# Two block sums moved behind a weight slice at the turn to gate/up, and the last token tile's addition moved ahead of a scaling

## The chip, the cores and the metric

The kernel runs on one core of one Trainium2 chip. The metric is the device time of one execution in microseconds (us). The engines named below are TensorE (PE in the profile, with its weight loads as PEld), VectorE (DVE), ScalarE (ACT), GpSimd (POOL) and SyncE (SP), which issues the DMA transfers.

## What is computed

One decoder layer for 1024 tokens of width 1024, all in float32: a mixer of three head groups, then a gated feed-forward block, each behind a normalisation, with another normalisation ahead of the residual addition. The parts that the change touches are the last two lines:

```python
x = x + rms_norm(mix @ w_out[l], ln_attn_post[l])
h = rms_norm(x, ln_ffn_pre[l])
f = (jax.nn.silu(h @ ffn_w_gate[l]) * (h @ ffn_w_up[l])) @ ffn_w_down[l]
x = x + rms_norm(f, ln_ffn_post[l])
```

## The kernel before, in words

Each float32 factor is split into a high part (a cast, on ScalarE) and a low part (source minus high part, on VectorE), and TensorE adds up three products, high by high, high by low and low by high. Feed-forward products are formed by a seven-product block scheme (P1 to P7 for gate/up, one set for each of 22 units of 128 columns; D1 to D7 for the down projection) in place of eight, so block sums of the hidden state and of the weights are needed as well.

`QT` holds the hidden state, transposed. `headH`/`headL` and `b22H`/`b22L` are the high and low parts of its plain blocks; `topH`/`topL` are those of its block sums. For each of the four pairs of token tiles `j`, `sums(j, parts)` forms four sums on VectorE, 128x512 each, in this order: part 0 is b12, part 1 is b22, part 2 is b11 and b21. Each one counts the semaphore `top_sum` up by one. `SUMS_AT[j]` says what count each of the four sums of pair `j` has brought about, and by it ScalarE knows when it may cut: `top_cut(i)` (line 2082) makes the high part of entry `i` of this table,

```python
TOP_PARTS = ((0, "hi"), (0, "lo"), (1, "hi"), (1, "lo"), (2, "t2"), (3, "t2"), (2, "lo"), (3, "lo"), (2, "t4"), (3, "t4"))
```

and `top_rest(i)` (line 2334) the low part on VectorE, counting `top_done`. A "lo" entry needs b11, a "t4" entry needs b21. P6, P7, P5 and P4 are the products that read `topH`/`topL`; they want `top_done` at 6, 8, 8 and 10.

The weights of product number `s` are cut by `cut_hi(s)` (ScalarE, line 2102) and `cut_lo(s)` (VectorE, line 2339) into one of eight slots `f_W`. Products 0 to 7 are P1 and P2 of units 0 to 3; 8 is P6, 9 is P7, 10 is P5 of unit 0, 11 is P2 of unit 4, and so on. A product is 12 matmuls of 128x512, and begins when `lo_done` says that its slice is cut. P5 adds into the bank of PSUM in which P6 stands, so it also waits for `u2_done`, which ScalarE's `snap_second` (line 2115) gives once it has copied P6's result out. `snap_second` of unit 0 waits in turn for `top_done` at 10.

The order of each engine is written out by hand. At the turn ScalarE's reads `top_cut(6), top_cut(7), snap_first(2), cut_hi(9), top_cut(8), top_cut(9)`, then, in the loop over products, `cut_hi(10)` to `cut_hi(13)` and `snap_second(0)`. VectorE's reads `cut_lo(8), sums(2, (2,)), sums(3, (2,)), top_rest(6), top_rest(7), cut_lo(9), top_rest(8), top_rest(9)`, then `cut_lo(10)`.

At the end, the last four products (D3 of the last round, one for each pair of token tiles 4 to 7) are added to what stands in `QT` by `add_out` (VectorE, line 2372). ScalarE then squares the result (line 2654) and takes the mean (line 2685), GpSimd takes the power -1/2 (line 2694), and VectorE multiplies by the gain (`gain_late`, lines 2667 and 2664), and scales and adds the residual (`norm`, line 2710, which waits for its `gain_late`; for tile 7 `norm_half`, line 2719, in two halves). SyncE stores each finished tile.

Of the kernel before, what the change touches and what calls it, by code (L numbers as in the profile page):

```python
# [25 lines left out]
NT = S // P  # L26
# [1651 lines left out]
def out_and_ffn(nc, core, x, x1, w_gate, w_up, w_pairs, act_pairs, keep, mem, fin):  # L1678
# [91 lines left out]
            return tensor[:, k, j * P:(j + 1) * P]  # L1770
        return tensor[:, k, :].rearrange("p k (h q) -> p k h q", h=2)[:, :, :, j * P:(j + 1) * P]

    SUMS_AT = ((1, 2, 3, 4), (5, 6, 7, 8), (9, 10, 13, 14), (11, 12, 15, 16))
    TOP_NEEDS = {"hi": 3, "lo": 2, "t2": 1, "t4": 3}

    room = lambda n: QT[:, n // 2, (n % 2) * HALF:(n % 2 + 1) * HALF]
# [266 lines left out]
    def act_program(act):  # L2043
# [34 lines left out]
        def top_cut(i):  # L2078
            j, what = TOP_PARTS[i]
            act.wait_ge(y_done, NT)  # L2080
            act.wait_ge(top_sum, SUMS_AT[j][TOP_NEEDS[what]])
            act.copy(top_part(topH, j, what), top_part(QT, j, what)).then_inc(top_hi, 1)
# [149 lines left out]
    def dve_program(dve):  # L2232
# [35 lines left out]
        def sums(j, parts):  # L2268


            at_ = lambda k0, h: QT[:, k0:k0 + 4, h * HALF + j * P:h * HALF + (j + 1) * P]
            b11, b12, b21, b22 = at_(0, 0), at_(0, 1), at_(4, 0), at_(4, 1)
            if 0 in parts:
                dve.wait_ge(raw_done, TILE.index(j + 4) + 1)
                dve.wait_ge(head_done, j + 1)
                dve.tensor_tensor(b12, b12, b11, ALU.subtract).then_inc(top_sum, 1)
            if 1 in parts:
                dve.wait_ge(top_sum, SUMS_AT[j][0])
                dve.wait_ge(b22_done, j + 1)
                dve.tensor_tensor(b22, b22, b12, ALU.subtract).then_inc(top_sum, 1)  # L2280
            if 2 in parts:
                dve.wait_ge(top_sum, SUMS_AT[j][1])
                dve.tensor_tensor(b11, b22, b11, ALU.subtract).then_inc(top_sum, 1)
                dve.tensor_tensor(b21, b21, b22, ALU.subtract).then_inc(top_sum, 1)

        def first_weight_sums():
# [44 lines left out]
        def top_rest(i):  # L2331
            j, what = TOP_PARTS[i]
            dve.wait_ge(top_hi, i + 1)
            dve.tensor_tensor(top_part(topL, j, what), top_part(QT, j, what), top_part(topH, j, what).bitcast(F32),
                              ALU.subtract).then_inc(top_done, 1)

        def cut_lo(s):
            dve.wait_ge(hi_done, s + 1)
            dve.tensor_tensor(slot_part(s, 1), source(s), slot_part(s, 0).bitcast(F32), ALU.subtract).then_inc(lo_done, 1)  # L2339
# [40 lines left out]
        for t in range(NT - 1):  # L2380
            mean(0, t)
            residual(t)
            if t:
                hidden_cut(t - 1)
            mean(1, t)
            if t + 2 < NT:
                mix_lo(t + 2)
            normalise(t)
            if t == NT - 2:
                cut_lo(0)  # L2390
                cut_lo(1)
            if t in (4, 6):
                sums(t // 2 - 2, (0, 1, 2))
            if t == NT - 3:
                first_weight_sums()
        t = NT - 1
# [27 lines left out]
        top_rest(6)  # L2424
        top_rest(7)
        cut_lo(9)
        top_rest(8)
        top_rest(9)

        for s in range(NS):  # L2430
# [26 lines left out]
            if paired(s) and u == LAST_ROUND:  # L2457
                n = s - place["D5", LAST_ROUND, 0]
                if n == 0:
                    fin.first_means(dve)  # L2460
                elif 1 <= n < 4:
                    fin.norm(dve, n - 1)
                elif n >= 4:
                    if n == 4:
                        fin.half_means(dve)
                    if n < 7:
                        fin.norm(dve, n - 1)
                        fin.gain_late(dve, n)
        fin.norm(dve, NT - 2)
        wait_taken(dve, *seq[NS - 1])  # L2470
        fin.gain_late(dve, NT - 1)
# [405 lines left out]
```

## Time and profile before

| | before |
|---|---|
| median of 3 runs | 1224.7 us (1224.31 to 1227.16) |
| the profiled execution | 1224.95 us |
| its span, first to last instruction | 1223.1 us |
| TensorE busy | 1205.3 us, 99% of the span |
| VectorE busy | 860.3 us, 70% |
| ScalarE busy | 609.1 us, 50% |
| GpSimd busy | 180.0 us, 15% |
| mean granted TensorE clock | 0.998 |

Busy shares are averages over the whole span. Matmuls are pipelined, so a TensorE that is busy 99% of the time is one that hardly ever waits; the share does not say that it is at its peak. The profiled execution took 1.85 us more than its span.

### The profile page before, as it was taken

The page shows a single profiled execution, that of the slowest core. Times are in us where ns is not written, and L with a number is a line of the kernel's source. Part 1 is how long each engine was busy: PE and PEld are TensorE (multiplying, and loading weights), DVE is VectorE, ACT ScalarE, POOL GpSimd, SP SyncE. Part 2 cuts the span into 40 slices and gives each one's busy share as a digit, 9 for nine tenths or more (in the row PEclk, how much of TensorE's full clock was granted, in tenths as well). Part 3 has the DMA queues.
Part 4 walks back from the last instruction along what each step waited for, and adds up shares of the span by engine and source line. Part 5 has one row for each costly group of instructions (what it writes and reads, how often), then busy time and mean ns, then how long its engine had stood idle before and what let it go on. Part 6 is the DMA issues. An engine that isn't in the chain of part 4 may idle for free.

```text
span 1223.1 us, 18751 instructions
## 1 busy us (share of the span) xinstructions
PE 1205.3 (99%) x6586; PEld 1036.8 (85%) x6586; DVE 860.3 (70%) x1638; ACT 609.1 (50%) x1172; POOL 180.0 (15%) x153
## 2 busy tenths in 40 slices
PE   9999999999999999999999999999999999999997
PEld 7899788888999999888888888888888888888886
DVE  6423797968779765547966765756657568887888
ACT  5442787757677755434743333333333345544443
POOL 5230211111100000111001112201122021000014
PEclk9999999999999999999999999999999999999999
DMA  7303511137733000323213323133231356643443
GB/s 246 123 1 122 121 43 45 40 108 174 177 105 100 24 19 18 103 87 121 87 44 112 129 86 121 66 115 129 87 129 60 139 198 225 240 161 115 153 175 138
DMA packets 66834, 137.13 MB, mean 112 GB/s; under 512 B 8552, under 2 KB 27248, under 8 KB 66741
## 3 DMA queue, kind: packets, MB, share of 16 engines
q1 hardware_dynamic: 66596, 135.67, 34.7%
q8 instruction: 53, 0.87, 0.3%
q14 instruction: 41, 0.33, 0.1%
q10 hardware_dynamic: 144, 0.26, 0.1%
HBM read 90.52 MB, written 28.60 MB: 97 GB/s over the span
## 4 chain that ended last, share of the span: by engine, by line
PE 79%; DVE 9%; issue 4%; ACT 4%; DMA 3%; SPq 1%; POOL 0%; DVEq 0%; POOLq 0%; ACTq 0%
PE ps L2548 32%; PE ps L2578 14%; PE ps L1134 8%; PE ps L2492 4%; PE ps L1114 4%; PE ps L978 4%; PE ps L997 3%; PE ps L923 2%; PE ps L1079 2%; PE ps L1087 2%; PE ps L1012 1%; DVE ring L1515 1%; DMA m_qs<-m_qn 1%; PE ps L1145 1%; DVE m_rows_sb L1522 1%
## 5 line engine op out<-in xcount | busy, mean ns | idle before, releaser
L2548 PE MATMUL ps<-f_topH,f_W 128*128 128x512 f32 x704 | 220.7, 389 | 0.8 <-DVE f_W L2339 0.8
L2548 PEld LDWEIGHTS ps<-f_topH,f_W 128*128 128x128 f32 x704 | 132.1, 188 | 28.7 <-DVE f_W L2339 1.3
L2339 DVE TENSOR_TENSOR f_W<-f_scr,f_W 128x512 fp32r<-128x512 f32 (+1 forms) x128 | 89.8, 704 | 86.9 <-ACT f_W L2102 86.8
L2548 PE MATMUL ps<-f_topL,f_W 128*128 128x512 f32 x352 | 136.9, 389 | 0.0
L1134 PE MATMUL ps<-V,m_tw 128*128 128x66 f32 (+1 forms) x1056 | 127.8, 272 | 0.1
L2578 PE MATMUL ps<-f_headH,f_W 128*128 128x512 f32 x408 | 127.4, 389 | 0.5 <-DVE QT L2372 0.5
L1134 PEld LDWEIGHTS ps<-V,m_tw 128*128 128x128 f32 x1056 | 125.2, 192 | 2.6 <-DVE m_mix_n L1565 1.3
L2548 PE MATMUL ps<-f_headH,f_W 128*128 128x512 f32 x352 | 114.7, 390 | 0.0
L2102 ACT CAST f_W<-f_scr 128x512 fp32r<-128x512 f32 (+1 forms) x128 | 77.6, 610 | 30.0 <-PE ps L2578 15.7
L2578 PEld LDWEIGHTS ps<-f_headH,f_W 128*128 128x128 f32 x408 | 76.6, 188 | 16.7 <-issue 0.9
L2339 DVE TENSOR_TENSOR f_W<-ring,f_W 128x512 fp32r<-128x512 f32 x60 | 59.6, 1006 | 33.4 <-ACT f_W L2102 33.3
L2578 PE MATMUL ps<-f_headL,f_W 128*128 128x512 f32 x204 | 79.4, 389 | 0.0
L2548 PEld LDWEIGHTS ps<-f_topL,f_W 128*128 128x128 f32 x352 | 66.1, 188 | 13.7
L2548 PEld LDWEIGHTS ps<-f_headH,f_W 128*128 128x128 f32 x352 | 66.1, 188 | 13.7
L1320 ACT COPY m_tw<-ps 128x512 f32<-128x512 f32 (+1 forms) x104 | 57.7, 570 | 34.5 <-PE ps L1134 22.5
L2548 PE MATMUL ps<-f_headL,f_W 128*128 128x512 f32 x176 | 68.5, 389 | 0.0
L2578 PE MATMUL ps<-f_b22H,f_W 128*128 128x512 f32 x208 | 65.2, 389 | 0.0
L2492 PE MATMUL ps<-o_w,o_mH 128*128 128x512 f32 x224 | 60.5, 392 | 0.0
L997 PE MATMUL ps<-m_hH,m_wH 128*128 128x512 f32 x144 | 59.4, 413 | 0.7 <-ACT QT L1217 0.7
L2548 PE MATMUL ps<-f_b22H,f_W 128*128 128x512 f32 x176 | 57.7, 389 | 0.0
L2372 DVE TENSOR_TENSOR QT<-ps,QT 128x512 f32<-128x512 f32 x68 | 46.7, 686 | 15.7 <-PE ps L2578 15.7
L997 PE MATMUL ps<-m_hH,m_wL 128*128 128x512 f32 x144 | 56.6, 393 | 0.0
(283 smaller groups left out, 2644.0 us busy)
## 6 DMA issues: line engine op xcount, KB each, us to landing
act_pairs<-QT SPq DMA_DIRECT2D x77, 256.0 KB, 4.2
m_qs<-m_qn SPq DMA_DIRECT2D x128, 128.0 KB, 2.4
ring<-in_ffn_w_up SPq DMA_DIRECT2D x22, 512.0 KB, 3.7
f_stage<-act_pairs SPq DMA_DIRECT2D x40, 256.0 KB, 3.5
ring<-in_ffn_w_gate SPq DMA_DIRECT2D x19, 512.0 KB, 4.5
f_scr<-act_pairs SPq DMA_DIRECT2D x37, 256.0 KB, 3.3
ring<-in_ffn_w_down SPq DMA_DIRECT2D x11, 512.0 KB, 5.4
f_pair_up<-in_ffn_w_down SPq DMA_DIRECT2D x11, 512.0 KB, 6.8
```

The costliest lines, as they stand in the source:

```text
L923: return pe.matmul(ps[:, h, :], w[:, k % W_ITEMS, (h // 2) * P:(h // 2 + 1) * P], a[:, k, half_cols(h)], start=first, stop=last)
L978: ins = pe.matmul(ps[:, b + a, 0:VW_HALF], h[:, k, tok], wv[:, w, k, a * VW_HALF:(a + 1) * VW_HALF], start=(k == 0 and h is hH and w == 0) ...
L997: ins = pe.matmul(ps[:, bank, :], w[:, n % W_ITEMS, cols], a[:, k, hf * HALF:(hf + 1) * HALF], start=(k == 0 and w is wH and a is hH), sto ...
L1114: ins = pe.transpose(ps[:, bank, i * P:(i + 1) * P], rows, ident[:])
L1134: ins = pe.matmul(ps[:, SUMS, wide * i:wide * (i + 1)], tw[:, t % W_SLOTS, P * i:P * i + P], v, start=(kb == 0 and i == 0), stop=(kb == jo ...
L1320: act.copy(out, src).then_inc(kept_by["act"], 1)
L2102: act.copy(slot_part(s, 0), source(s)).then_inc(hi_done, 1)
L2339: dve.tensor_tensor(slot_part(s, 1), source(s), slot_part(s, 0).bitcast(F32), ALU.subtract).then_inc(lo_done, 1)
L2372: dve.tensor_tensor(part, product_, part, ALU.add).then_inc(y_added, 1)
L2492: ins = pe.matmul(ps[:, 2 * (t % 2) + hf, :], m[:, t % 2, k, :], w[k][:, a, hf * HALF:(hf + 1) * HALF], start=(k == 0 and m is mH and a == ...
L2548: ins = pe.matmul(ps[:, bank, :], whole[:, w, cols], halves[h][:, k0 + k, col:col + HALF], start=(begins and k == 0 and w == 0 and h == 0) ...
L2578: ins = pe.matmul(ps[:, bank, :], whole[:, w, k * P:(k + 1) * P], block(n)[h], start=(begins and k == 0 and w == 0 and h == 0), stop=(k == ...
```

## The change

On VectorE, part 2 of `sums` is split: b11 stays part 2 and b21 becomes part 3. For pairs 0 and 1 the four sums keep their order. For pairs 2 and 3 both b11 stay where they were, and both b21 now come after `cut_lo(9)`, the low part of P7's slice. `SUMS_AT` follows the new counts. ScalarE's order is as it was. At the end, `gain_late(6)` moves from ahead of `add_out` of tile 7 to behind it.

```diff
-    SUMS_AT = ((1, 2, 3, 4), (5, 6, 7, 8), (9, 10, 13, 14), (11, 12, 15, 16))
+    SUMS_AT = ((1, 2, 3, 4), (5, 6, 7, 8), (9, 10, 13, 15), (11, 12, 14, 16))
...
             if 2 in parts:
                 dve.wait_ge(top_sum, SUMS_AT[j][1])
                 dve.tensor_tensor(b11, b22, b11, ALU.subtract).then_inc(top_sum, 1)
+            if 3 in parts:
                 dve.tensor_tensor(b21, b21, b22, ALU.subtract).then_inc(top_sum, 1)
...
             if t in (4, 6):
-                sums(t // 2 - 2, (0, 1, 2))
+                sums(t // 2 - 2, (0, 1, 2, 3))
...
         top_rest(6)
         top_rest(7)
         cut_lo(9)
+        sums(2, (3,))
+        sums(3, (3,))
         top_rest(8)
         top_rest(9)
...
-                    if n < 7:
+                    if n < 6:
                         fin.norm(dve, n - 1)
                         fin.gain_late(dve, n)
+                    elif n == 6:
+                        fin.norm(dve, n - 1)
+        fin.gain_late(dve, NT - 2)
         fin.norm(dve, NT - 2)
         wait_taken(dve, *seq[NS - 1])
         fin.gain_late(dve, NT - 1)
```

VectorE at the turn before, from `cut_lo(8)` (slot `f_W0`) to `cut_lo(10)` (slot `f_W2`); line 2283 is b11, line 2284 is b21, line 2334 is `top_rest`:

```order
L2339 TENSOR_TENSOR f_W0<-f_scr,f_W0 128x512
L2283 TENSOR_TENSOR QT<-QT 128x4x128
L2284 TENSOR_TENSOR QT<-QT 128x4x128
L2283 TENSOR_TENSOR QT<-QT 128x4x128
L2284 TENSOR_TENSOR QT<-QT 128x4x128
L2334 TENSOR_TENSOR f_topL<-QT,f_topH 128x8x128 x2
L2339 TENSOR_TENSOR f_W1<-f_scr,f_W1 128x512
L2334 TENSOR_TENSOR f_topL<-QT,f_topH 128x4x128 x2
L2339 TENSOR_TENSOR f_W2<-f_scr,f_W2 128x512
```

The same stretch of VectorE after the change, in which b21 is line 2285, `cut_lo` line 2340 and `top_rest` line 2335:

```order
L2340 TENSOR_TENSOR f_W0<-f_scr,f_W0 128x512
L2283 TENSOR_TENSOR QT<-QT 128x4x128 x2
L2335 TENSOR_TENSOR f_topL<-QT,f_topH 128x8x128 x2
L2340 TENSOR_TENSOR f_W1<-f_scr,f_W1 128x512
L2285 TENSOR_TENSOR QT<-QT 128x4x128 x2
L2335 TENSOR_TENSOR f_topL<-QT,f_topH 128x4x128 x2
L2340 TENSOR_TENSOR f_W2<-f_scr,f_W2 128x512
```

Two instructions have gone from ahead of slot `f_W1` (P7's slice) to behind it; nothing was added or dropped.

ScalarE over the same stretch, with the semaphores that each instruction waits for, reads alike before and after (slot `f_W1` is `cut_hi(9)`, `f_W2` is `cut_hi(10)`, line 2115 is `snap_second(0)`):

```order
L2082 CAST f_topH<-QT 128x8x128 [waits o_top_sum,o_y_done] x2
L2110 COPY f_p1b<-ps 128x512 [waits o_squares,f_prod_done]
L2102 CAST f_W1<-f_scr 128x512 [waits f_prod_done,f_s_done]
L2082 CAST f_topH<-QT 128x4x128 [waits o_top_sum,o_y_done] x2
L2102 CAST f_W2<-f_scr 128x512 [waits f_prod_done,f_s_done]
L2102 CAST f_W3<-ring 128x512 [waits f_prod_done,ffn_in0]
L2102 CAST f_W4<-f_scr 128x512 [waits f_prod_done,f_s_done]
L2102 CAST f_W5<-ring 128x512 [waits f_prod_done,ffn_in1]
L2115 COPY QT<-ps 128x512 [waits o_top_done,f_prod_done]
```

What moved there is only the count that the four casts of line 2082 wait for: the second of the first pair now waits for 14 in place of 15, and the first of the second pair for 15 in place of 14, which the b21 behind slot `f_W1` brings about.

VectorE at the end before, from `norm(5)` to the last `norm_half`, with the semaphores waited for:

```order
L2710 SCALAR_TENSOR_TENSOR e_xt_up<-QT,e_rs,e_xt_up 128x1024 [waits e_late_gained,e_x_in1,e_gained,e_rs_done]
L2667 TENSOR_TENSOR QT<-QT,e_last_gain 128x512 [waits e_squares,e_g_in]
L2372 TENSOR_TENSOR QT<-ps,QT 128x512 [waits f_y_added,f_prod_done]
L2710 SCALAR_TENSOR_TENSOR e_xt_sums<-QT,e_rs,e_xt_sums 128x1024 [waits e_late_gained,e_x_in2,e_gained,e_rs_done]
L2664 TENSOR_TENSOR e_gained_last<-QT,e_last_gain 128x512 [waits e_g_in,f_y_added]
L2719 SCALAR_TENSOR_TENSOR e_xt_sums<-QT,e_rs,e_xt_sums 128x512 [waits e_late_gained,e_x_in3,e_gained,e_rs_done]
```

And after:

```order
L2716 SCALAR_TENSOR_TENSOR e_xt_up<-QT,e_rs,e_xt_up 128x1024 [waits e_late_gained,e_x_in1,e_gained,e_rs_done]
L2373 TENSOR_TENSOR QT<-ps,QT 128x512 [waits f_y_added,f_prod_done]
L2673 TENSOR_TENSOR QT<-QT,e_last_gain 128x512 [waits e_squares,e_g_in]
L2716 SCALAR_TENSOR_TENSOR e_xt_sums<-QT,e_rs,e_xt_sums 128x1024 [waits e_late_gained,e_x_in2,e_gained,e_rs_done]
L2670 TENSOR_TENSOR e_gained_last<-QT,e_last_gain 128x512 [waits e_g_in,f_y_added]
L2725 SCALAR_TENSOR_TENSOR e_xt_sums<-QT,e_rs,e_xt_sums 128x512 [waits e_late_gained,e_x_in3,e_gained,e_rs_done]
```

The addition of tile 7 and the gain of tile 6 have changed places, so `norm(6)` now stands right behind the gain that it waits for.

## Rows read from the trace of the kernel before

**Rows 1.** The page: the span.

```profile
span 1223.1 us, 18751 instructions
```

**Rows 2.** Waits of TensorE over the whole span: waiter, awaited, us in total, times, longest.

```profile
PE ps L2578 <- DVE QT L2372: 0.5, 1, 0.5
```

**Rows 3.** Timeline of VectorE at the turn: start, us, line, operation, count.

```profile
605.38 0.68 DVE L2283 TENSOR_TENSOR QT<-QT 128x512 f32<-128x512 f32 x1
...
607.79 2.35 DVE L2334 TENSOR_TENSOR f_topL<-QT,f_topH 128x1024 fp32r<-128x1024 f32 x2
610.06 0.68 DVE L2339 TENSOR_TENSOR f_W<-f_scr,f_W 128x512 fp32r<-128x512 f32 x1
```

**Rows 4.** Timeline of ScalarE at the turn.

```profile
606.15 1.05 ACT L2082 CAST f_topH<-QT 128x1024 fp32r<-128x1024 f32 x1 [1.67 <-DVE QT L2283]
607.36 1.05 ACT L2082 CAST f_topH<-QT 128x1024 fp32r<-128x1024 f32 x1 [0.16 <-DVE QT L2283]
608.31 0.58 ACT L2110 COPY f_p1b<-ps 128x512 f32<-128x512 f32 x1
608.79 0.62 ACT L2102 CAST f_W<-f_scr 128x512 fp32r<-128x512 f32 x1
609.31 1.14 ACT L2082 CAST f_topH<-QT 128x512 fp32r<-128x512 f32 x2
...
612.44 0.58 ACT L2115 COPY QT<-ps 128x512 f32<-128x512 f32 x1
```

**Rows 5.** Timeline of TensorE's matmuls at the turn.

```profile
610.80 0.50 PE L2548 MATMUL ps<-f_topH,f_W 128*128 128x512 f32 x1 [0.85 <-DVE f_W L2339]
```

**Rows 6.** Timeline of TensorE's weight loads, P7's last to the next product's first.

```profile
613.22 0.41 PEld L2548 LDWEIGHTS ps<-f_topH,f_W 128*128 128x128 f32 x2
...
616.16 0.19 PEld L2548 LDWEIGHTS ps<-f_headH,f_W 128*128 128x128 f32 x1
```

**Rows 7.** Timeline of VectorE, sums of pair 1: the second waits for the first.

```profile
583.67 0.69 DVE L2280 TENSOR_TENSOR QT<-QT 128x512 f32<-128x512 f32 x1
584.39 0.69 DVE L2283 TENSOR_TENSOR QT<-QT 128x512 f32<-128x512 f32 x1
```

**Rows 8.** Busy time by stretch: PE, PEld, DVE, ACT, POOL, clock, DMA share, GB/s.

```profile
605.00:615.00 10.00, 9.15 (x40) 7.24 (x39) 9.87 (x15) 7.87 (x13) 0.00 (x0) 1.00 0.01 2
620.00:1060.00 440.00, 440.00 (x1943) 364.33 (x1942) 295.20 (x405) 164.15 (x306) 70.19 (x44) 1.00 0.37 128
1216.00:1219.00 3.00, 0.00 (x0) 0.00 (x0) 2.84 (x4) 1.02 (x3) 1.64 (x2) 1.00 0.43 175
1219.00:1223.10 4.10, 0.00 (x0) 0.00 (x0) 1.41 (x2) 0.00 (x0) 0.24 (x1) 0.54 0.64 256
```

**Rows 9.** Timeline of VectorE in the last round and at the end.

```profile
1185.81 0.69 DVE L2372 TENSOR_TENSOR QT<-ps,QT 128x512 f32<-128x512 f32 x1 [0.82 <-PE ps L2578]
...
1215.76 0.68 DVE L2667 TENSOR_TENSOR QT<-QT,e_last_gain 128x512 f32<-128x512 f32 x1
1216.36 0.68 DVE L2372 TENSOR_TENSOR QT<-ps,QT 128x512 f32<-128x512 f32 x1
1216.96 1.27 DVE L2710 SCALAR_TENSOR_TENSOR e_xt_sums<-QT,e_rs,e_xt_sums 128x1024 f32<-128x1024 f32 x1
1218.16 0.68 DVE L2664 TENSOR_TENSOR e_gained_last<-QT,e_last_gain 128x512 f32<-128x512 f32 x1
1219.28 0.75 DVE L2719 SCALAR_TENSOR_TENSOR e_xt_sums<-QT,e_rs,e_xt_sums 128x512 f32<-128x512 f32 x1 [0.44 <-POOL e_rs L2694]
```

**Rows 10.** Timeline of TensorE at its end.

```profile
1215.30 0.39 PE L2578 MATMUL ps<-f_b22H,f_W 128*128 128x512 f32 x1
```

**Rows 11.** Timeline of ScalarE at the end.

```profile
1217.08 0.63 ACT L2654 ACTIVATE e_last_junk<-QT 128x512 f32<-128x512 f32 x1 [1.34 <-DVE QT L2372]
```

**Rows 12.** Timeline of GpSimd at the end.

```profile
1215.81 1.03 POOL L2694 TENSOR_TENSOR e_rs<-e_ms,o_mhalf 128x1 f32<-128x1 f32 x1 [1.36 <-ACT e_ms L2685]
1218.20 1.04 POOL L2694 TENSOR_TENSOR e_rs<-e_ms,o_mhalf 128x1 f32<-128x1 f32 x1 [1.36 <-ACT e_ms L2685]
```

## The prediction, made before the changed kernel ran

> **What bounds the kernel now.** I read the page first: the span is 1223.1 us [rows 1], and TensorE is busy for 99% of it (the table above). Then the busy times by stretch: from 620 to 1060 us TensorE shows no idle time at all, 1943 recorded matmuls without a gap, at a granted clock of 1.00 [rows 8]. So whatever delays TensorE at the turn, ahead of 620 us, delays everything behind it; the list of waits has one further wait of TensorE in the feed-forward part, 0.5 us on line 2578 [rows 2]. Then the timelines at the two places of the change.
>
> At the turn TensorE stands still once: P7 begins at 610.80 us after 0.85 us without a matmul, released by the low part of its slice on VectorE [rows 5]. That instruction ran from 610.06 for 0.68 us, so TensorE begins 0.06 us after its end [rows 3, 5]. VectorE works without a gap up to there, so what stands ahead of the slice sets the start of P7: b11 from 605.38, three more sums of the same kind, and two of the 1024-wide `top_rest` from 607.79 on [rows 3].
>
> After the turn the products follow one another. In rows 6, the second load of the pair that begins at 613.22 is P5's first (613.22 + 0.41 - 0.19 = 613.44), and the next product begins at 616.16: 2.72 us for an unhindered product. P7, which began after a wait at 610.80, took 2.64 us up to P5's first load [rows 5, 6]; after a wait the first loads stand a little closer together.
>
> At the end TensorE is done at 1215.69 (1215.30 + 0.39) [rows 10], and the last chain is: addition of tile 7 on VectorE at 1216.36, square on ScalarE at 1217.08, power on GpSimd at 1218.20 for 1.04 us, last scaling on VectorE at 1219.28, which waited 0.44 us for GpSimd [rows 9, 11, 12]. The hand-over from GpSimd to VectorE takes 0.04 us (1218.20 + 1.04 to 1219.28).
>
> **The turn, step by step.** The clock times are those of before; nothing ahead of 605.38 moves.
>
> *P7's slice.* ScalarE's first "lo" cut began at 606.15, 0.09 us after b11 of pair 2 ended (605.38 + 0.68 = 606.06) [rows 3, 4], and stays there, to 607.20. The second began at 607.36, after a wait of 0.16 us for the third sum [rows 4]. Now it needs only the second: sums follow each other by 0.60 us (as the two instructions at 1215.76 and 1216.36 do [rows 9]), so b11 of pair 3 ends at 606.66, and the cut begins as soon as ScalarE is free: 606.15 + 0.95 = 607.10, with 0.95 from the distance of such a cast to its follower, 607.36 to 608.31 [rows 4]. All that follows on ScalarE up to P7's high part is 0.26 us earlier; that one goes from 608.79 to 608.53 and ends at 609.15. VectorE is free at 606.58 now but must wait for the first cut: 607.20 + 0.04 = 607.24 in place of 607.79. Two `top_rest` take 2.27 us (607.79 to 610.06 [rows 3]), so the slice begins at 609.51 and ends at 610.19. P7 begins at 610.25: **0.55 us sooner**. The removal of 1.20 us of sums is worth less than half of that, since VectorE then waits for ScalarE.
>
> *What is late next.* The two b21 run at 610.11 and 610.71, to 610.79 and 611.39. ScalarE's next instructions are the two "t4" casts, which need them, and everything of ScalarE stands behind. Before, the casts ran at 609.31 and 609.83 (609.31 + 1.14 - 0.62) [rows 4]. Now the first begins at 610.79 + 0.09 = 610.88, the second at 611.39 + 0.09 = 611.48: 1.65 us late. Behind the second come four weight cuts and then the copy of P6's result, `snap_second(0)`, 2.61 us from the second cast to the copy (609.83 to 612.44 [rows 4]). No instruction waits for anything in that stretch, so the 1.65 us are handed on in full: the copy begins at 614.09 and ends at 614.67. Its other condition, the last `top_rest`, is met sooner: that one's cut ends at 611.48 + 0.62 = 612.10, and VectorE needs some 0.7 us from there. P5's own slice is not last either: its high part begins at 611.48 + 0.52 = 612.00 and ends at 612.62, its low part ends near 613.4.
>
> *P5.* Before, the copy ended at 613.02 and P5's first load came at 613.44: a slack of 0.42 us, of which 0.06 is the hand-over. Now P7 lets P5 go at 610.25 + 2.64 = 612.89, and the copy lets it go at 614.67 + 0.06 = 614.73. P5 stands still for 1.84 us. The product after it begins at 614.73 + 2.64 = 617.37 in place of 616.16: **1.21 us later**, with the 0.55 us already inside. As TensorE has no idle time from 620 to 1060 us, nothing there takes this up. The wait of 0.5 us behind it [rows 2] hangs on VectorE and through it on earlier products, so I let it stand as it is; bound 0 to 0.5 us taken up.
>
> Bounds of the turn: the 0.55 us gained in full if P5 need not wait; 1.21 us and some 0.2 us more if the hand-overs between engines in this chain are each worse by a few hundredths.
>
> **The end, step by step.** In the last round VectorE's additions wait for TensorE (0.82 us at 1185.81 [rows 9]), so the whole end moves with TensorE, and I work in the times of before. The addition of tile 7 takes the place of the gain, at 1215.76, where TensorE is done since 1215.69 [rows 9, 10]. It ends 0.60 us sooner, and so does the power on GpSimd, since ScalarE and GpSimd were both free (ScalarE waited 1.34 us for the addition, GpSimd 1.36 us for ScalarE [rows 11, 12]): it would release the last scaling at 1218.68. But VectorE itself becomes the later one. The gain of tile 6 runs at 1216.36, and `norm(6)` right behind waits for its result: an instruction that waits for the one just ahead begins 0.72 us after it (583.67 to 584.39 [rows 7]) in place of 0.60. So `norm(6)` begins at 1217.08, 0.12 us late, the gain of tile 7 1.20 us later (1216.96 to 1218.16 [rows 9]), at 1218.28, and the last scaling, which waits for that gain, 0.72 us behind, at 1219.00 in place of 1219.28: **0.28 us sooner**. Bounds: 0.60 if the two waits on VectorE cost nothing; 0.12 us lost if the store of tile 6, which leaves that much later, sets the end.
>
> **The sum.** 1224.95 + 1.21 - 0.28 = **1225.9 us**, made against the profiled execution's own time, which is 1.85 us above its span and 0.25 us above the median of the three runs. All edits else (the counts, the split of `sums` for pairs 0 and 1) change no order and no instruction, and cost nothing.
>
> **Rivals.** *The gain stands.* If ScalarE's wait for b21 did not reach P5, TensorE would keep the 0.55 us: 1224.95 - 0.55 - 0.28 = 1224.1 us. For it: P4, the first reader of the "t4" parts, comes two products after P5. Against it: the copy of P6's result stands behind those casts on ScalarE, and had only 0.36 us to spare. That ScalarE does hold back work that could run shows before the change: the copy of a P1 result at 608.31 stood behind the wait of 0.16 us at 607.36, and behind one of 1.67 us at 606.15 [rows 4].
>
> *No effect at the turn.* If P7's slice is set by something else, or the later wait of 0.5 us and the transfers behind it take the delay up, only the end is left: 1224.95 - 0.28 = 1224.7 us. Against it: the slice's high part would be there at 609.15, before VectorE asks for it, and no gap from 620 to 1060 us can take anything up.
>
> *The clock falls.* Two stops close to each other, 0.3 and about 1.5 us without a matmul, could make the granted clock drop to its lower level, 1.2 GHz in place of 2.4; a product then takes 2.72 us more. One product so would give 1228.6 us, which is the edge of 0.3%, two 1231.3 us; it decides as soon as one whole product of 12 matmuls behind P5's wait runs at that level. Against it: the stretch from 605 to 615 us, with the stop of 0.85 us in it, shows 1.00, and so do the 3 us from 1216 on, in which no matmul runs at all; only the stretch behind those shows 0.54 [rows 8]. The Trainium skill (TensorE: Matmul & The Clock Gate, section "A second HAM failure mode: psum-queue depth-cycling") speaks for this rival: it tells of a kernel in which short idle times between groups of matmuls made the clock swing between its two levels. The trace does not agree so far: its one stop at this place left the clock at 1.00.
>
> **How the numbers follow.** The forecast gets 0.80, the gain that stands 0.09, no effect at the turn 0.08, the clock 0.03. The forecast's own bounds are 1225.1 (0.60 at the end, 0.5 us taken up) to 1226.5 (0.2 worse at the turn, 0.12 lost at the end). The runs shown lie from 0.6 us below the profiled execution to 2.2 above, their median 0.25 below, so I widen to 1224.3 to 1226.9. A measurement of this kernel can tell a change of about 0.3%, 3.7 us, from none. Only the clock goes beyond that: slower 0.03, faster 0.01 for what I have not thought of, the rest 0.96.
>
> **What would show it.** Right: P7 at about 610.25 with a stop of 0.3 us; ScalarE's "t4" casts with a wait for VectorE's b21, near 610.9 and 611.5; the copy of P6's result near 614.1; a stop of TensorE ahead of P5 of about 1.5 us (counted from the end of the matmul before), now put down to ScalarE; every later product some 1.2 us late; `norm(6)` 0.72 us behind its gain, and the last scaling without a wait for GpSimd. Wrong: P5 following P7 without a stop; a TensorE gap elsewhere that shrinks by as much; a granted clock below 1.00 behind 614 us; an end that comes no sooner behind TensorE's last matmul than the 7.4 us of before (1215.69 to 1223.1).

## The result, and the profile after

After the change the median is **1226.68 us** over 20 executions (1224.39 to 1230.03), against 1224.23 us over 20 of before. One of those 20, at 1332.48 us, is far from all others and does not enter the comparison. The ratio is **1.0017** (95% interval 1.0009 to 1.0025): slower by 1.1 to 3.1 us. That is inside the forecast range and inside 0.3%, but some 2 us where 1 was forecast.

The profiled execution of after happens to be its slowest, 1230.03 us. Its span (the page), and of TensorE's waits (the view of [rows 2]) the two that concern the change:

```profile
span 1228.2 us, 18751 instructions
```

```profile
PE ps L2554 <- ACT QT L2115: 1.5, 1, 1.5
...
PE ps L2554 <- DVE f_W L2340: 0.3, 1, 0.3
```

P7's wait for its slice has shrunk from 0.85 [rows 5] to 0.3 us, and a new wait of 1.5 us stands beside it: for ScalarE's copy of P6's result. The wait of 0.5 us on the line of the additions [rows 2] does not occur in this execution.

The span is 5.1 us longer than that of before, but most of that lies ahead of the change. P6's first weight load comes at 611.33 us after and came at 606.84 before: **4.49 us** late, in a stretch in which both programs are the same. So the clock times below are to be read less 4.49. Windows of after, columns as in [rows 8]:

```profile
609.49:619.49 10.00, 8.17 (x35) 6.15 (x34) 9.29 (x14) 7.12 (x12) 0.00 (x0) 1.00 0.00 0
620.00:1060.00 440.00, 440.00 (x1942) 364.30 (x1942) 298.73 (x410) 164.87 (x307) 70.18 (x44) 1.00 0.37 125
619.00:624.00 5.00, 4.70 (x21) 3.91 (x22) 4.83 (x9) 3.50 (x8) 0.00 (x0) 1.00 0.00 0
40.00:60.00 20.00, 19.91 (x112) 17.77 (x112) 6.59 (x13) 6.56 (x12) 1.67 (x1) 0.91 0.50 167
280.00:300.00 20.00, 17.75 (x111) 16.29 (x110) 12.53 (x48) 11.36 (x31) 2.31 (x3) 0.83 0.72 172
```

The first two rows answer to those of [rows 8], and the third goes on behind P5's wait: at the turn the clock is 1.00, and from 620 to 1060 us TensorE again has no idle time, so nothing gives back what the turn loses. The last two rows have a granted clock of 0.91 and 0.83, where the same windows of before have 1.00. The 4.49 us arose in the second of these stretches. Two instructions of ScalarE, first in before and then in after, show it:

```profile
289.42 0.20 ACT L1324 ACTIVATE m_esink<-m_esink 128x4 f32<-128x4 f32 x1 [0.43 <-DVE m_esink L1536]
297.07 0.91 ACT L1290 ACTIVATE m_rows_swa<-m_rows_swa,m_neg 128x256 f32<-128x256 f32 x2 [1.19 <-DVE m_neg L1499]
```

```profile
289.46 0.21 ACT L1324 ACTIVATE m_esink<-m_esink 128x4 f32<-128x4 f32 x1 [0.43 <-DVE m_esink L1536]
301.49 0.92 ACT L1290 ACTIVATE m_rows_swa<-m_rows_swa,m_neg 128x256 f32<-128x256 f32 x2 [2.16 <-DVE m_neg L1499]
```

After is 0.04 us late at the first and 4.42 at the second. Whatever the lower clock from 40 to 60 us cost had been taken up by then. A part of the 4.42 us, 1.2 us, is a longer wait of ScalarE for a transfer (2.46 us in place of 1.29); the rest arises where the clock is lower.

The turn after, VectorE (b11 is line 2283, `top_rest` 2335, the slice 2340, b21 2285):

```profile
609.87 1.28 DVE L2283 TENSOR_TENSOR QT<-QT 128x512 f32<-128x512 f32 x2
611.72 2.36 DVE L2335 TENSOR_TENSOR f_topL<-QT,f_topH 128x1024 fp32r<-128x1024 f32 x2 [0.57 <-ACT f_topH L2082]
614.00 0.68 DVE L2340 TENSOR_TENSOR f_W<-f_scr,f_W 128x512 fp32r<-128x512 f32 x1
614.60 1.28 DVE L2285 TENSOR_TENSOR QT<-QT 128x512 f32<-128x512 f32 x2
```

ScalarE over the same stretch: the "lo" casts, the "t4" casts, the copy of P6's result:

```profile
610.64 2.00 ACT L2082 CAST f_topH<-QT 128x1024 fp32r<-128x1024 f32 x2 [1.67 <-DVE QT L2283]
...
615.37 1.22 ACT L2082 CAST f_topH<-QT 128x512 fp32r<-128x512 f32 x2 [1.73 <-DVE QT L2285]
...
618.58 0.57 ACT L2115 COPY QT<-ps 128x512 f32<-128x512 f32 x1
```

TensorE's matmuls: the first of P7 and the first of P5, and then the weight loads of P6, P5 and the product behind P5:

```profile
614.73 0.50 PE L2554 MATMUL ps<-f_topH,f_W 128*128 128x512 f32 x1 [0.30 <-DVE f_W L2340]
...
619.30 0.47 PE L2554 MATMUL ps<-f_topH,f_W 128*128 128x512 f32 x1 [1.53 <-ACT QT L2115]
```

```profile
611.33 0.19 PEld L2554 LDWEIGHTS ps<-f_topH,f_W 128*128 128x128 f32 x1
...
619.26 0.19 PEld L2554 LDWEIGHTS ps<-f_topH,f_W 128*128 128x128 f32 x1 [1.92 <-DVE f_W L2340]
...
621.91 0.19 PEld L2554 LDWEIGHTS ps<-f_headH,f_W 128*128 128x128 f32 x1
```

The idle time in brackets names who ended it. VectorE, once held by nothing, now waits 0.57 us for the first cast; ScalarE waits 1.73 us for b21; TensorE waits 1.53 us for ScalarE. The load at 619.26 is put down to the slice, but the slice (617.24 to 617.93) had long been done; the matmul behind it names the copy, which ended at 619.15.

The end after: VectorE (answers to [rows 9]), then GpSimd (to [rows 12]), TensorE's last matmul (to [rows 10]), and VectorE's queue in the chain that ended last (start, us, what; DVEq is a waiting instruction in the queue):

```profile
1220.80 0.68 DVE L2373 TENSOR_TENSOR QT<-ps,QT 128x512 f32<-128x512 f32 x1
1221.40 0.68 DVE L2673 TENSOR_TENSOR QT<-QT,e_last_gain 128x512 f32<-128x512 f32 x1
1222.28 1.28 DVE L2716 SCALAR_TENSOR_TENSOR e_xt_sums<-QT,e_rs,e_xt_sums 128x1024 f32<-128x1024 f32 x1 [0.20 <-DVE QT L2673]
1223.48 0.68 DVE L2670 TENSOR_TENSOR e_gained_last<-QT,e_last_gain 128x512 f32<-128x512 f32 x1
1224.36 0.75 DVE L2725 SCALAR_TENSOR_TENSOR e_xt_sums<-QT,e_rs,e_xt_sums 128x512 f32<-128x512 f32 x1 [0.20 <-DVE e_gained_last L2670]
```

```profile
1220.84 0.54 POOL L2700 TENSOR_TENSOR e_rs<-e_ms,o_mhalf 128x1 f32<-128x1 f32 x1 [1.36 <-ACT e_ms L2691]
1222.63 1.32 POOL L2700 TENSOR_TENSOR e_rs<-e_ms,o_mhalf 128x1 f32<-128x1 f32 x1 [1.25 <-ACT e_ms L2691]
```

```profile
1220.34 0.39 PE L2584 MATMUL ps<-f_b22H,f_W 128*128 128x512 f32 x1
```

```profile
1221.47 0.61 DVE QT L2673
...
1222.11 0.02 DVEq L2708
1222.13 0.05 issue
1222.18 0.05 DVEq L2715
1222.23 0.04 issue
1222.28 0.06 DVE e_xt_sums L2716
```

The last scaling waits no more for GpSimd but for its own gain. It comes 4.02 us behind the start of TensorE's last matmul (1220.34 to 1224.36); before it was 3.98 (1215.30 to 1219.28 [rows 9, 10]). The addition did come sooner, 0.46 us behind that matmul's start in place of 1.06, and the end gained nothing from it.

### The profile page after: what moved, and what is told of

The parts are those of the page before. It is cut to its first block, busy times and chain, and to the rows that moved or that the text cites. A ratio compares the mean times of both kernels' runs of the same rounds, so it can differ in the third digit from the quotient of the medians.

```text
span 1228.2 us, 18751 instructions
## 1 busy us (share of the span) xinstructions
PE 1210.6 (99%) x6586; PEld 1042.2 (85%) x6586; DVE 860.0 (70%) x1638; ACT 609.1 (50%) x1172; POOL 180.8 (15%) x153
## 4 chain that ended last, share of the span: by engine, by line
PE 81%; DVE 8%; issue 4%; ACT 4%; DMA 2%; SPq 1%; POOL 0%; DVEq 0%; ACTq 0%
PE ps L2554 32%; PE ps L2584 16%; PE ps L1134 8%; PE ps L2498 4%; PE ps L1114 4%; PE ps L978 4%; PE ps L997 3%; PE ps L923 3%; PE ps L1079 2%; PE ps L1087 2%; PE ps L1012 1%; DVE ring L1515 1%; DMA m_qs<-m_qn 1%; PE ps L1145 1%; DVE m_rows_sb L1522 1%
```

## The experiments

In each trace I measure three distances, which take out how late the execution is ahead of P6: the **turn**, from P6's first load to the first load of the product behind P5 (after: 621.91 - 611.33 = 10.58); the **middle**, from there to the start of TensorE's last matmul (1220.34 - 621.91 = 598.43); the **end**, from there to the end of the span (1228.2 - 1220.34 = 7.86). The columns besides are the last scaling's start behind the last matmul's, P5's stop, and the wait of TensorE for an addition in the last rounds ([rows 2]).

| kernel | P6 at | turn | middle | end | last scaling | P5's stop | later wait |
|---|---|---|---|---|---|---|---|
| before | 606.84 | 9.32 | 599.14 | 7.80 | 3.98 | none | 0.5 |
| after | 611.33 | 10.58 | 598.43 | 7.86 | 4.02 | 1.53 | none |
| e1_turn_only | 609.22 | 10.59 | 598.67 | 7.82 | 3.97 | 1.51 | none |
| e2_end_only | 604.82 | 9.31 | 599.15 | 7.92 | 4.02 | none | 0.5 |
| e3_turn_mended | 609.50 | 8.80 | 598.82 | 7.88 | 4.03 | none | 0.2 |
| e4_casts_later | 605.18 | 9.78 | 598.39 | 7.85 | 4.03 | 0.63 | none |
| e5_gains_paired | 605.55 | 10.59 | 598.40 | 7.86 | 3.98 | 1.53 | none |
| e6_gain_waited_last | 605.27 | 10.58 | 599.08 | 7.77 | 3.90 | 1.53 | 0.4 |
| e7_change_again | 609.56 | 10.68 | 598.42 | 7.94 | 4.03 | 1.51 | none |
| e8_longer_stop | 607.66 | 14.50 | 600.35 | 7.89 | 4.02 | 3.21 | 1.1 |
| e9_turn_mended_end_before | 610.91 | 8.82 | 598.39 | 7.88 | 3.97 | none | none |
| e10_power_first | 605.32 | 10.64 | 598.99 | 8.55 | 4.08 | 1.55 | 0.3 |
| e11_before_again | 606.86 | 9.55 | 598.39 | 7.80 | 3.98 | none | none |
| e12_change_third | 606.59 | 10.58 | 598.72 | 7.91 | 4.03 | 1.55 | none |

**e1_turn_only** is after with the order of before at the end:

```diff
-                    if n < 6:
+                    if n < 7:
                         fin.norm(dve, n - 1)
                         fin.gain_late(dve, n)
-                    elif n == 6:
-                        fin.norm(dve, n - 1)
-        fin.gain_late(dve, NT - 2)
```

> Only the turn of the change; the end is as before. Distances from P6's first weight load do not depend on what comes ahead of it. From that load to the first load of the product behind P5 it was 9.32 us before and 10.58 with the whole change. The forecast's theory (the two sums behind P7's slice make ScalarE's casts, and behind them the copy of P6's result, late): 10.6 again, P7 sooner by 0.55, a stop of about 1.5 us ahead of P5 that ScalarE's copy ends. The rival that the end's edit had a part in it: a value between 9.3 and 10.6. End, from TensorE's last matmul to the end of the span: 7.8 us as before if the end's edit is worth something of its own, here left out. Time: 1.2 us above before.

Median 1227.11 us, ratio 1.0019 (1.0004 to 1.0033). The turn alone has the whole loss: its distance is that of after, 10.59.

**e2_end_only** is before with the new order at the end (the same lines the other way round).

> Only the end of the change; the turn is as before. The forecast gave the end 0.28 us. The profile of the changed kernel shows the addition of tile 7 sooner by 0.60 us, and then two waits of VectorE for its own instruction just ahead, 0.88 us from start to start in place of the 0.72 that I took. By that theory the end is worth nothing: from the last matmul's start to the end of the span 7.8 us as before, within 0.1. By the forecast 7.5. If the changed kernel's end only looked long since TensorE finished late there, 7.5 too. Turn: 9.3 us from P6's first load to the first load of the product behind P5. Time: equal to before within 0.3 us.

Median 1223.67 us, ratio 0.9992 (0.9977 to 1.0008): no difference that can be told. The turn is that of before (9.31), the last scaling that of after (4.02): the reorder at the end takes its own 0.04 us later, without any help from the turn.

**e3_turn_mended** takes the b21 off the path of the copy: ScalarE copies P6's result ahead of the "t4" casts, the copy asks only for the readers of P7's parts, and the two last `top_rest` go behind.

```diff
-            eng.wait_ge(top_done, len(TOP_PARTS))
+            eng.wait_ge(top_done, len(TOP_PARTS) if u else 8)
...
-        top_cut(8)
-        top_cut(9)
...
                 snap_second(u)
+                if u == 0:
+                    top_cut(8)
+                    top_cut(9)
...
-        top_rest(8)
-        top_rest(9)
...
+            if s == 6:
+                top_rest(8)
+                top_rest(9)
```

> The change, with ScalarE's two casts that need b21 put behind the copy of P6's result, that copy waiting for the eighth low part in place of the tenth (it overwrites only b12, which the last two do not read), and the last two low parts put later on VectorE. If the casts' wait on ScalarE is the cause of P5's stop: no stop ahead of P5, P7 still 0.55 us sooner than before, so 8.8 us from P6's first load to the first load of the product behind P5 (9.32 before, 10.58 with the change). If the low part of P5's slice on VectorE, late by the two sums, were the cause: P5 still stops, about 0.5 to 0.6 us, and the distance stays near 9.5. Time: 0.5 us under before, 1.8 us under the change.

ScalarE and TensorE of e3:

```profile
613.78 0.59 ACT L2115 COPY QT<-ps 128x512 f32<-128x512 f32 x1
614.26 1.15 ACT L2082 CAST f_topH<-QT 128x512 fp32r<-128x512 f32 x2
```

```profile
612.90 0.50 PE L2556 MATMUL ps<-f_topH,f_W 128*128 128x512 f32 x1 [0.30 <-DVE f_W L2341]
```

The copy runs ahead of the casts, the stop of P7 is 0.30 us as in after, and P5 has none. The turn is 8.80: 0.52 us shorter than before. So the gain at P7 is real, and what turned it into a loss was that the copy of P6's result stood behind the b21, both by ScalarE's order and by its own wait for the last low parts; e4 takes the two apart. The whole time, 1223.96 us, ratio 0.9999 (0.9982 to 1.0015), cannot show so little: the interval reaches from 2.2 us less to 1.8 us more.

**e4_casts_later** moves only the "t4" casts, behind the four weight cuts, and leaves the copy's condition as it is.

```diff
-        top_cut(8)
-        top_cut(9)
...
                 cut_hi(n)
+                if n == 13:
+                    top_cut(8)
+                    top_cut(9)
```

> The change, with ScalarE's two casts put behind the weight cuts of products 10 to 13 but still ahead of the copy of P6's result. A half dose: by the theory of ScalarE's queue the casts then hardly wait for VectorE, the last low part ends 7.2 us after the start of the cut of P6's low slice on VectorE's count, near 613.0 in the time scale of before, and the copy, which waits for it, ends near 613.7; P5 begins at 613.7 in place of 614.7, and the distance from P6's first load to the first load of the product behind P5 is 9.5 us. By the rival, a cost of the two sums on VectorE alone, the order of ScalarE is no matter and the distance stays 10.6. Time: 0.2 us above before at the turn.

```profile
611.61 0.58 ACT L2115 COPY QT<-ps 128x512 f32<-128x512 f32 x1 [0.89 <-DVE f_topL L2336]
```

Now the copy's other condition is last: ScalarE waits 0.89 us for the last `top_rest`, which in after had come 1.27 us ahead of the copy (there the two last low parts end at 617.31 and the copy begins at 618.58). P5 stops for 0.63 us, the turn is 9.78, 0.28 us more than expected. Median 1226.05, ratio 1.0008 (0.9991 to 1.0024). Of the 1.78 us between after and e3, moving the casts gives 0.80, and freeing the copy from the last parts, with these put later on both engines, 0.98.

**e5_gains_paired** puts both gains ahead of the scaling of tile 6, so that no scaling stands right behind its gain:

```diff
         fin.gain_late(dve, NT - 2)
-        fin.norm(dve, NT - 2)
         wait_taken(dve, *seq[NS - 1])
         fin.gain_late(dve, NT - 1)
+        fin.norm(dve, NT - 2)
```

> The change, and at the end the gain of tile 7 moved ahead of the scaling of tile 6, so that no instruction of VectorE waits for the one just ahead of it. With the change the two scalings each began 0.88 us behind such a gain, 0.28 us more than the 0.60 at which two 512-wide instructions follow each other. If these waits ate the end's 0.6 us, the last scaling pair now begins 0.5 us sooner behind TensorE's last matmul, unless the power on GpSimd comes later (it took 1.04 us before, 1.32 with the change): from the last matmul's start to the start of the last two scalings 4.0 us before (1215.30 to 1219.28) and with the change (1220.34 to 1224.36), 3.5 by this theory, 3.7 if GpSimd's power is then last. If something else sets the end (the stores), the scalings move and the end of the span does not: 7.8 us from the last matmul's start again. Turn as with the change, 10.6 us.

VectorE and GpSimd of e5:

```profile
1216.81 1.27 DVE L2716 SCALAR_TENSOR_TENSOR e_xt_sums<-QT,e_rs,e_xt_sums 128x1024 f32<-128x1024 f32 x1
1218.52 0.75 DVE L2725 SCALAR_TENSOR_TENSOR e_xt_sums<-QT,e_rs,e_xt_sums 128x512 f32<-128x512 f32 x1 [0.44 <-POOL e_rs L2700]
```

```profile
1216.84 1.64 POOL L2700 TENSOR_TENSOR e_rs<-e_ms,o_mhalf 128x1 f32<-128x1 f32 x1 [1.25 <-ACT e_ms L2691]
```

Both waits on VectorE are gone, and GpSimd is late in their place: its power starts 0.60 us sooner behind the last matmul than before (2.30 us for 2.90) but lasts 1.64 us, and ends 0.40 us behind the scaling. The last scaling stands at 3.98, where it was. Median 1225.63, ratio 1.0016 (1.0005 to 1.0027), the turn's loss being in it.

**e6_gain_waited_last** leaves the order of after and exchanges two waits, so that a scaling waits for its gain behind its wait for x:

```diff
         dve.wait_ge(self.rs_done, max(t - M_PAIRS + 2, 1))
-        self.wait_gained(dve, t)
         dve.wait_ge(self.x_in[t % 4], 16 * (t // 4 + 1))
+        self.wait_gained(dve, t)
```

> The change, with the scalings' waits in another order: the wait for the gain of the instruction just ahead comes last, behind the wait for the residual's load. In the chain of waits of the changed kernel the queue of VectorE shows two separate waits (0.02 and 0.05 us) between the end of the gain and the scaling, 0.20 us in all. If the wait that stands behind the gain's own costs there, one of them goes from the path: the scaling begins 0.72 us behind the gain in place of 0.88, both times, and the last scalings begin 0.3 us sooner, 3.7 us behind the last matmul's start. If any wait for the instruction just ahead costs 0.28 us whatever its order, 0.88 stays. Turn as with the change, 10.6 us.

VectorE of e6:

```profile
1216.00 0.67 DVE L2673 TENSOR_TENSOR QT<-QT,e_last_gain 128x512 f32<-128x512 f32 x1
1216.81 1.28 DVE L2716 SCALAR_TENSOR_TENSOR e_xt_sums<-QT,e_rs,e_xt_sums 128x1024 f32<-128x1024 f32 x1
1218.01 0.68 DVE L2670 TENSOR_TENSOR e_gained_last<-QT,e_last_gain 128x512 f32<-128x512 f32 x1
1218.83 0.75 DVE L2725 SCALAR_TENSOR_TENSOR e_xt_sums<-QT,e_rs,e_xt_sums 128x512 f32<-128x512 f32 x1
```

Gain to scaling is 0.81 and 0.82 us in place of 0.88 twice, and the last scaling comes at 3.90, 0.12 us sooner than in after. So the wait that stood behind the decisive one cost 0.06 to 0.07 us, but a scaling right behind its gain costs more than 0.72 either way. Median 1226.65, ratio 1.0014 (1.0000 to 1.0027).

**e7_change_again** and **e12_change_third** are after once more, **e11_before_again** is before once more, all without an edit.

> The changed kernel once more, for what the forecast left over: it measured 2.1 us above before (1.1 to 3.1), while its profiled execution spent only 0.6 us more than before from P6's first load on, and was 4.5 us late ahead of that, where the programs are alike. If that early lateness is chance (the profiled executions so far reach P6 at 604.8 to 611.3 us, whatever the kernel), the pooled difference settles near 1 us and P6 may be reached at any time in that range. If the change itself slows executions ahead of the turn, or lets the granted clock fall behind P5's stop in executions whose trace is not here, the difference stays near 2 us; then the mean granted clock of its executions lies below that of before too, and in this trace the clock may show below 1.00 between 620 and 660 us.

> The changed kernel a third time, for the half of the measured difference that the trace from P6 on does not show. If the rest is a systematic effect ahead of P6 or of the granted clock, this run too is 2 us above before; if it was chance, the pooled difference of the three sets comes down towards 1.3 us (1.26 at the turn and 0.06 at the end). Turn 10.6 us, stop ahead of P5 1.5 us, and a granted clock of 1.00 from 610 to 640 us unless such stops lower it in some executions.

> The kernel before, once more, for the spread: its difference from itself is nothing, and an interval that leaves 1 out would say how far the comparisons here can be trusted. Its trace gives another value for the stretch ahead of P6 (604.8 to 611.3 us in the traces so far) and for the later wait of TensorE on the down projection's addition (0.5 us in the two traces with the old turn; if that wait belongs to the old turn, it is there again, if it is chance, it may be missing): 9.32 us at the turn, 599.1 us with the wait or 598.4 without from there to the last matmul, 7.8 us at the end.

e7: median 1227.15, ratio 1.0018 (1.0007 to 1.0029). e12: 1225.58, 1.0015 (1.0000 to 1.0030). e11: 1224.45, 1.0002 (0.9993 to 1.0011). In the table the turn repeats (10.68 and 10.58; 9.55 with a stop of 1.05 us at P7), the end too. The place of P6 and the later wait do not: before has the later wait in one trace and not in the other.

**e8_longer_stop** makes the stop of P5 longer, to see the clock rival. 24 subtractions of one column, which the result doesn't use, stand ahead of the b21:

```diff
         cut_lo(9)
+        for n in range(24):
+            dve.tensor_tensor(fin.pad[:, n:n + 1], headH[:, 0, n:n + 1].bitcast(F32), headH[:, 1, n:n + 1].bitcast(F32), ALU.subtract)
         sums(2, (3,))
...
+        self.pad = sb("pad", [P, 32])
```

> The change with 24 one-element instructions, of no use to the result, on VectorE behind P7's slice, ahead of the two sums. They follow each other by 0.06 to 0.08 us, so the casts and the copy come 1.5 to 1.9 us later and P5's stop grows from 1.5 to 3.0 to 3.4 us: 12.1 to 12.5 us from P6's first load to the first load of the product behind P5. By the forecast's theory all of it goes into the time, 2.7 to 3.1 us above before at the turn less the half microsecond that the later wait gives back. By the rival of the clock a longer stop makes the granted clock fall to its lower level behind P5: then matmuls behind it stand 0.45 us apart in place of 0.23 for some microseconds, and the time is 5 us or more above before.

TensorE of e8 at P5, and its windows:

```profile
617.33 0.76 PE L2556 MATMUL ps<-f_topH,f_W 128*128 128x512 f32 x1 [3.21 <-ACT QT L2115]
617.89 0.63 PE L2556 MATMUL ps<-f_topL,f_W 128*128 128x512 f32 x1
```

```profile
610.00:615.00 5.00, 3.79 (x16) 2.48 (x14) 4.86 (x30) 1.60 (x3) 0.00 (x0) 1.00 0.00 0
615.00:620.00 5.00, 2.67 (x6) 2.15 (x7) 4.83 (x9) 3.85 (x8) 0.00 (x0) 0.65 0.01 3
620.00:625.00 5.00, 5.00 (x17) 3.95 (x16) 2.75 (x5) 2.15 (x4) 0.00 (x0) 0.67 0.36 105
625.00:630.00 5.00, 5.00 (x24) 4.14 (x23) 1.73 (x4) 1.42 (x3) 0.00 (x0) 1.00 0.00 0
```

Behind a stop of 3.21 us the matmul takes 0.63 us where it takes 0.39, and the clock of two windows falls to 0.65 and 0.67: a part of each ran at the lower of its two levels, 1.2 GHz in place of 2.4. From 625 us on it is 1.00 again. The turn is 3.92 us longer than that of after, of which the longer stop is 1.68 (3.21 - 1.53): 2.24 us are the lower clock, inside P5 alone, and the next product is slowed too. Median 1231.03, ratio 1.0051 (1.0033 to 1.0069). That is one execution. The stop of 1.53 us in after left the clock at 1.00 (619 to 624 us), and so did those of 1.51 to 1.55 us in the six other traces with the change's turn (e1, e5, e6, e7, e10, e12).

**e9_turn_mended_end_before** is the turn of e3 with the end of before.

> The version that the runs so far point to: the turn of the change with ScalarE's two casts behind the copy of P6's result, and the end of the kernel before. By the forecast's theory of the turn 8.8 us from P6's first load to the first load of the product behind P5 (9.32 before, 10.6 with the change) and, with the old end, 7.8 us from the last matmul's start to the end. That is 0.5 us under before and 2 us under the change; half a microsecond more or less stands for the later wait of 0 to 0.5 us on line 2372 or its like. If the mended turn costs something that the traces from P6 on do not show, the time is not under before's.

Median 1225.77, ratio 1.0009 (0.9994 to 1.0024); the turn is 8.82 again, the last scaling 3.97. In time it is not shown to be better than before: the 0.5 us that the turn gains lie inside the interval, which reaches from 0.7 us less to 2.9 us more.

**e10_power_first** is e5 with a wait ahead of the scaling of tile 6, until GpSimd's last power is done, so that VectorE stands still beside it.

```diff
+        dve.wait_ge(fin.rs_done, M_PAIRS + 1)
         fin.norm(dve, NT - 2)
```

> The gains paired, and the scaling of tile 6 held back until GpSimd has given tile 7's power. With the gains paired alone that power took 1.64 us, from 1216.84 to 1218.48, and ended 0.40 us behind the scaling of tile 6 (1216.81 to 1218.08), which has two inputs in SBUF. If that scaling holds GpSimd back, the power now takes 0.5 to 0.6 us, since VectorE stands idle behind the second gain, and ends 2.3 to 2.4 us behind the start of the addition of tile 7 in place of 3.48. If GpSimd's time varies by itself, it takes 1.0 us or more as before. The last scaling gains nothing by it (about 4.1 us behind the last matmul's start, 3.98 with the gains paired), as the scaling of tile 6 now comes after the power.

GpSimd of e10, then VectorE, then the stores (KB each, median us from issue to landing):

```profile
1217.25 0.54 POOL L2701 TENSOR_TENSOR e_rs<-e_ms,o_mhalf 128x1 f32<-128x1 f32 x1 [1.25 <-ACT e_ms L2692]
```

```profile
1217.83 1.28 DVE L2717 SCALAR_TENSOR_TENSOR e_xt_sums<-QT,e_rs,e_xt_sums 128x1024 f32<-128x1024 f32 x1 [0.54 <-POOL e_rs L2701]
1219.03 0.75 DVE L2726 SCALAR_TENSOR_TENSOR e_xt_sums<-QT,e_rs,e_xt_sums 128x512 f32<-128x512 f32 x1
```

```profile
out<-e_xt_sums SPq DMA_DIRECT2D x2, 256.0 KB, 2.6
```

The same power takes 0.54 us when VectorE is idle: it was VectorE that held it. But the end is 0.69 us longer than that of e5 (8.55 for 7.86). The last scaling is only 0.10 us later, but the two stores of the last tile land 2.6 us after their issue where they took 2.1 in e5: the store of tile 6 was issued only 0.67 us ahead of them, and 1.19 us in e5. That the shorter distance made them slower is not tested. One execution was timed, 1225.26 us.

## Why the prediction held, and which of its terms did not

**The turn: right at each step.** After's clock times less 4.49, beside the forecast: P7 at 610.24 (forecast 610.25) with a stop of 0.30 us; the "t4" casts at 610.88 (610.88), put down to b21; the copy of P6's result at 614.09 (614.09); P5's first load at 614.77 (614.73); the next product at 617.42 (617.37). The loss is 1.26 us where 1.21 was forecast. e3 shows the chain that was argued: with the copy ahead of the casts, the same move gives 0.52 us. The copy's other condition was met sooner, as forecast: the last `top_rest` ended at 612.82 (617.31 less 4.49). e4 shows that it becomes the last one, by 0.89 us, as soon as the casts are out of the way.

**The end: the term that was mis-sized.** Forecast -0.28 us; measured +0.04 in the last scaling (3.97 to 3.98 in the four traces with the old order, 4.02 to 4.03 in the seven with the new) and about +0.07 in the end (7.80 to 7.88, and 7.85 to 7.94). The prediction's own sign of being wrong came true here: from the end of TensorE's last matmul to the end of the span it is 7.5 us (1220.73 to 1228.2), no sooner than the 7.4 of before. The failing step is "an instruction that waits for the one just ahead begins 0.72 us after it", taken from [rows 7]. There the second sum waits for one thing. A scaling waits for four, each in an instruction of its own in VectorE's queue, and the chain shows two of them between the end of the gain and the scaling: line 2708, which waits for the gain, and line 2715, which waits for the residual's load. That makes 0.88 us, twice: 2 x 0.16 = 0.32 us, which is the gap between -0.28 and +0.04. e6 confirms part of it: with the decisive wait last, 0.81 and 0.82. What the rest of the difference to 0.72 is, no run tells apart.

The bound of 0.60 us, "if the two waits on VectorE cost nothing", was wrong too. By the prediction's own distances VectorE without these waits would run the gain at 1216.36, the scaling at 1216.96, the gain of tile 7 at 1218.16 and the last scaling at 1218.76: that is 0.52 us sooner and not 0.60. And GpSimd's power was taken for a fixed 1.04 us, done at 1218.68, 0.60 us sooner. In after it begins 0.61 us sooner but lasts 1.32 us, and ends 3.61 us behind the start of the last matmul (1220.34 to 1223.95) in place of 3.94. That was not the limit there, as the last scaling began 0.41 us after it. It is the limit in e5, where both waits are gone and the power lasts 1.64 us: the last scaling stands where before's stood.

**The clock rival** is real as a mechanism (e8), but no trace of this change shows it: at the turn the clock was 1.00 behind the stop of 1.53 us. The Trainium skill (TensorE: Matmul & The Clock Gate, section "A second HAM failure mode: psum-queue depth-cycling") tells of a kernel whose frequent short idle times between groups of matmuls make the clock swing between its two levels. No run here shows such a swing: after has two short stops and no fall at the turn, and e8 has one fall, behind one stop of 3.21 us.

**The other rivals.** That the gain stands needed P5 not to wait; it waited 1.53 us. That later waits take the loss up: the 0.5 us of [rows 2] is there in before and e2 and not in after, so in this pair of traces the middle is 0.71 us shorter after. But e11, which is before, has the short middle too (598.39), and e6, with the change, the long one (599.08). It comes and goes with the execution.

**What remains of the size.** The number came near partly by luck: the forecast's base, 1224.95, lay 0.72 us above the 1224.23 of before beside which the change was timed, and from 1224.23 the same sum gives 1225.2, 1.5 us below what was measured. By the traces the change costs 1.26 + 0.06 = 1.3 us; the times say 2.0: 1226.86 us in the mean over 42 executions of the change (after, e7, e12) and 1224.86 over 104 of before (those timed beside the experiments, and e11). Part of the difference may be chance ahead of the change. In the five traces with P6 behind 609 us (after, e1, e3, e7, e9) the window from 40 to 60 us has a clock of 0.91; in the others it has 1.00. Three of the five have a second fall: 0.83 from 280 to 300 us in after, 0.91 from 130 to 150 us in e7 and e9. All five are among the eleven traces of kernels in which the b21 moved; the three with the old turn (before, e2, e11) have no such fall, but three are too few to tell. The mean clock over the 42 was 0.99714 and over the 104 it was 0.99762. A straight line through all 146, with the clock and the kernel as its two terms, has 1.0 us for each 0.001 of clock and 1.5 us for the change, with an interval of about 1.0 to 2.0. With that the 1.3 us agree. That the lower clock was chance and not an effect of the change is argued from the programs, which are the same ahead of P6, and not shown; nor does an execution's mean clock say where it fell, so that a fall behind P5's stop in an execution without a trace is not ruled out. It would take many more executions, and this part of the cause stays open.

## What to carry to other kernels

When an instruction is moved back on one engine, look up who waits for it, and then what stands behind that waiter in its own queue: here two casts that nobody needed for two products held up a copy that the very next one needed. Before moving the producer, move its waiter too (e3), and then ask which condition is last in its place (e4). A bound taken from a self-wait should come from an instruction with the same list of waits, and a step on an engine that "was free" should be looked at beside whatever will then run on its neighbours.

## What the runs showed that I had not expected

**GpSimd's power is held by VectorE.** A power of one column takes 0.54 us beside the addition, which reads one operand from PSUM (1220.84 in after), and with VectorE idle from 1217.30 us on (e10). Where it begins beside an instruction of VectorE that has both tensors in SBUF, it ends 0.39 to 0.40 us behind that instruction: 1219.24 behind the gain that ended at 1218.84 before [rows 9, 12], 1223.95 behind 1223.56 in after, 1218.48 behind 1218.08 in e5. The 1.04 us in [rows 12] was thus a gain's time, not the power's own. Moving the addition forward put the power under a scaling of 1.27 us in place of a gain of 0.68.

The Trainium skill (SBUF — State Buffer, section "Who interferes with whom") states this: a VectorE instruction with two SBUF inputs contends with a GpSimd instruction that reads SBUF. It calls the pair of ports that the two engines share an exclusive lock, and says that the order of issue decides who blocks. The traces agree: 0.54 us against 1.32 and 1.64, and in these cases VectorE's instruction had begun first.

**A fall of the clock inside a dense stretch.** In the one trace of e8, behind 3.21 us without a matmul, the clock of two windows of 5 us was 0.65 and 0.67 (e8), at a cost of more than 2 us beside the stop itself.
